# Gate and up products of a feed-forward layer: high and low parts of x streamed together, their sums added at eviction

### Which function is being tuned?

```python
def swiglu(h, w_gate_up, w_down):
    gu = h @ w_gate_up
    g, u = gu[..., :D_FF], gu[..., D_FF:]
    return (jax.nn.silu(g) * u) @ w_down

for l in range(DEPTH):
    ...
    x = x + swiglu(rms_norm(x, norm_ffn[l]), w_gate_up[l], w_down[l])
```

### What was edited?

`thi` and `tlo` become two halves of one tile, `both`. In every pair but the first, a gate or up product of high weights takes 512 columns, the 256 of the high and the 256 of the low x, into one bank; the low weights by high x are added to its first half. Gate and up so take two banks per chunk, and each has two partial sums. ScalarE copies the second halves to `small_gu`, VectorE adds the first halves into `gu`, and gate and up are read from there. In the first pair the products stay 256 columns wide, in another order. The products wait for the add of two chunks before, where they waited for the multiply by up.

```diff
--- before.py
+++ after.py
-        thi = sb("thi", [P, KC, SEQ], F32R)
-        tlo = sb("tlo", [P, KC, SEQ], F32R)
+        both = sb("both", [P, 2, KC, SEQ], F32R)
+        thi, tlo = both[:, 0], both[:, 1]
...
+        small_gu = [qkv[:, 0, 1536 + 512 * b:2048 + 512 * b].rearrange("p (j n) -> p j n", j=2) for b in range(2)]
+        gu = [qkv[:, 1, 512 + 512 * b:1024 + 512 * b].rearrange("p (j n) -> p j n", j=2) for b in range(2)]
...
+        small_out = signal("small_out", FCH)
+        gu_done = signal("gu_done", FCH)
...
+        def gu_banks(b, j):
+            return ps[:, 2 * b:2 * b + 2, 256 * j:256 * j + 256]
...
+                def small_step(pair, b):
+
+                    act.wait_ge(used[(U_FFN + b) % RING].sem, used_after(layer, U_FFN + b, pair))
+                    if not_first(pair):
+                        act.wait_ge(gu_done.sem, gu_done.at(layer, pair * 2 + b - 1))
+                    act.activation(small_gu[b], gu_banks(b, 1), ACT.Copy).then_inc(small_out.sem, 1)
+
                 def silu_step(pair, b):
 
                     act.wait_ge(gate_done.sem, gate_done.at(layer, pair * 2 + b + 1))
@@ -680,20 +696,26 @@
                     act.activation(silu_g[b], gate_n[b], ACT.Silu).then_inc(silu_done.sem, 1)
...
                 with act.Fori(1, PAIRS - 1) as i:
+                    small_step(i, 0)
                     silu_step(i, 0)
                     split_hi(layer, U_FFN, i + 1)
                     split_hi(layer, U_FFN + 2, i)
+                    small_step(i, 1)
                     silu_step(i, 1)
                     split_hi(layer, U_FFN + 1, i + 1)
...
-                dve.tensor_copy(rs_row, ps[:, 2, 0:SEQ]).then_inc(row_out.sem, 1)
+                dve.tensor_copy(rs_row, ps[:, 4, 0:SEQ]).then_inc(row_out.sem, 1)
                 dve.wait_ge(row_out.sem, row_out.at(layer, 1))
...
                 def gate_step(pair, b):
 
-                    dve.wait_ge(used[(U_FFN + b) % RING].sem, used_after(layer, U_FFN + b, pair))
+                    f = pair * 2 + b
+                    dve.wait_ge(small_out.sem, small_out.at(layer, f + 1))
+                    dve.tensor_tensor(gu[b], gu_banks(b, 0), small_gu[b], ALU.add).then_inc(gu_done.sem, 1)
+                    dve.wait_ge(gu_done.sem, gu_done.at(layer, f + 1))
                     if not_first(pair):
 
                         dve.wait_ge(silu_done.sem, silu_done.at(layer, pair * 2 + b - 1))
-                    dve.tensor_tensor(gate_n[b], ps[:, b, 0:256], rs_row, ALU.mult).then_inc(gate_done.sem, 1)
+                    dve.tensor_tensor(gate_n[b], gu[b][:, 0, :], rs_row, ALU.mult).then_inc(gate_done.sem, 1)
 
                 def glu_step(pair, b):
 
                     f = pair * 2 + b
                     dve.wait_ge(silu_done.sem, silu_done.at(layer, f + 1))
-                    dve.tensor_tensor(act_f[b], ps[:, b, 256:512], silu_g[b], ALU.mult).then_inc(glu.sem, 1)
+                    dve.tensor_tensor(act_f[b], gu[b][:, 1, :], silu_g[b], ALU.mult).then_inc(glu.sem, 1)
...
                     pe.wait_ge(hi_done[s].sem, hi_done[s].at(layer, fill(U_FFN + b, pair) + 1))
-                        pe.wait_ge(glu.sem, glu.at(layer, pair * 2 + b - 1))
-                    for j in range(2):
-                        acc = ps[:, b, 256 * j:256 * j + 256]
-                        for part, (w_part, x_part) in enumerate(((whi, thi), (wlo, thi), (whi, tlo))):
-                            if part == 1 and j == 0:
+                        pe.wait_ge(gu_done.sem, gu_done.at(layer, pair * 2 + b - 1))
+                        for j in range(2):
+                            bank = 2 * b + j
+                            for k in range(KC):
+                                a = (2 * k + j) * P
+                                pe.matmul(ps[:, bank, :], whi[s][:, a:a + P], both[:, :, k, :], start=(k == 0), stop=False)
+                            if j == 0:
                                 pe.wait_ge(lo_done[s].sem, lo_done[s].at(layer, fill(U_FFN + b, pair) + 1))
-                            if part == 2 and j == b == 0 and not not_first(pair):
-                                pe.wait_ge(t_lo.sem, t_lo.at(layer, 4 * X_FFN + 4))
+                            for k in range(KC):
+                                a = (2 * k + j) * P
+                                ins = pe.matmul(ps[:, bank, 0:256], wlo[s][:, a:a + P], thi[:, k, :], start=False,
+                                                stop=(k == KC - 1))
+                        ins.then_inc(used[s].sem, 1)
+                        return
+                    for part, (w_part, x_part) in enumerate(((whi, thi), (wlo, thi), (whi, tlo))):
+                        if part == 1:
+                            pe.wait_ge(lo_done[s].sem, lo_done[s].at(layer, fill(U_FFN + b, pair) + 1))
+                        if part == 2 and b == 0:
+                            pe.wait_ge(t_lo.sem, t_lo.at(layer, 4 * X_FFN + 4))
+                        for j in range(2):
+                            acc = ps[:, 2 * b + j, 0:256] if part < 2 else ps[:, 2 * b + j, 256:512]
                             for k in range(KC):
                                 a = (2 * k + j) * P
                                 ins = pe.matmul(acc, w_part[s][:, a:a + P], x_part[:, k, :],
-                                                start=(k == 0 and part == 0), stop=(k == KC - 1 and part == 2))
+                                                start=(k == 0 and part != 1), stop=(k == KC - 1 and part > 0))
                     ins.then_inc(used[s].sem, 1)
...
-                pe.matmul(ps[:, 2, 0:SEQ], ones[:], rs_diag, start=True, stop=True).then_inc(row_ps.sem, 1)
+                pe.matmul(ps[:, 4, 0:SEQ], ones[:], rs_diag, start=True, stop=True).then_inc(row_ps.sem, 1)
                 gate_up(0, 1)
```

More of the change, by code:

```diff
@@ L682, in _ @@
                 split_hi(layer, U_FFN + 2)
+                small_step(0, 0)
                 silu_step(0, 0)
                 split_hi(layer, U_FFN, 1)
+                small_step(0, 1)
                 silu_step(0, 1)
@@ L690, in _ @@
                     split_hi(layer, U_FFN + 2, i)
+                    small_step(i, 1)
                     silu_step(i, 1)
                     split_hi(layer, U_FFN + 1, i + 1)
+                small_step(PAIRS - 1, 0)
                 silu_step(PAIRS - 1, 0)
@@ L696, in _ @@
                 split_hi(layer, U_FFN + 2, PAIRS - 1)
+                small_step(PAIRS - 1, 1)
                 silu_step(PAIRS - 1, 1)
```

### Where does the old version spend its time?

One profiled execution on the slowest core, in us unless ns is written; L12 is line 12 of the kernel. 1 busy time (PEld: TensorE's weight loads), 2 busy tenths in 40 slices (PEclk: granted clock), 3 DMA queues, 4 the chain that ended last, 5 costly groups with the idle time before them and its releaser, 6 DMA issues.

```text
span 832.0 us, 11776 instructions
## 1 busy us (share of the span) xinstructions
PE 749.0 (90%) x4476; PEld 658.6 (79%) x4476; DVE 525.5 (63%) x890; ACT 350.2 (42%) x488; POOL 190.8 (23%) x107
## 2 busy tenths in 40 slices
PE   5989679988699999999989967899888999999997
PEld 4877458867589999999878755688677999999996
DVE  5699653577765656466566985555666566556553
ACT  5754354425423433343346525435344434343331
POOL 5058520352420000000231782106324000000000
PEclk9999758998899999999999987599868999999999
DMA  8844520043336557765477443101513457765651
GB/s 310 335 152 152 184 95 1 20 133 102 101 108 196 151 161 218 205 173 151 159 251 256 143 151 128 52 1 51 152 52 103 150 153 210 204 188 151 179 174 50
DMA packets 122654, 122.83 MB, mean 148 GB/s; under 512 B 2944, under 2 KB 95232, under 8 KB 122624
## 3 DMA queue, kind: packets, MB, share of 16 engines
q1 hardware_dynamic: 119744, 113.26, 44.8%
q0 software_dynamic: 2160, 7.87, 2.7%
q10 hardware_dynamic: 720, 1.32, 0.5%
HBM read 121.38 MB, written 1.05 MB: 147 GB/s over the span
## 4 chain that ended last, share of the span: by engine, by line
PE 65%; DVE 25%; ACT 4%; issue 2%; DMA 2%; POOL 1%; ACTq 0%; DVEq 0%; POOLq 0%
PE ps L1451 29%; PE ps L1153 8%; PE ps L1466 5%; PE ps L1467 5%; PE ps L1468 5%; DVE wlo L716 4%; PE ps L1223 3%; DVE ny L728 2%; DVE nt L727 2%; DVE lam_z L921 2%; PE ps L1239 2%; PE ps L1402 1%; DVE sq L911 1%; DVE xn L744 1%; DVE nv L731 1%
## 5 line engine op out<-in xcount | busy, mean ns | idle before, releaser
L716 DVE TENSOR_TENSOR wlo<-raw,whi 128x2048 fp32r<-128x2048 f32 x80 | 190.5, 2403 | 35.3 <-ACT whi L491 35.1
L491 ACT ACTIVATE whi<-raw 128x2048 fp32r<-128x2048 f32 (+1 forms) x108 | 200.1, 1873 | 28.9 <-PE ps L1153 15.8
L418 POOL TENSOR_TENSOR wlo<-raw,whi 128x2048 fp32r<-128x2048 f32 (+1 forms) x28 | 122.6, 4388 | 371.0 <-ACT whi L491 370.9
L680 ACT ACTIVATE qkv<-qkv 128x256 f32<-128x256 f32 x44 | 18.4, 418 | 236.3 <-DVE qkv L1062 236.3
L1451 PE MATMUL ps<-thi,whi 128*128 128x256 f32 x704 | 102.3, 289 | 1.4 <-ACT thi L496 1.4
L1451 PE MATMUL ps<-thi,wlo 128*128 128x256 f32 x704 | 101.4, 288 | 0.0
L1451 PEld LDWEIGHTS ps<-thi,whi 128*128 128x128 f32 x704 | 96.1, 197 | 5.3 <-ACT thi L496 2.0
L1451 PE MATMUL ps<-tlo,whi 128*128 128x256 f32 x704 | 98.9, 283 | 0.0
L1451 PEld LDWEIGHTS ps<-thi,wlo 128*128 128x128 f32 x704 | 93.7, 198 | 0.0
L1451 PEld LDWEIGHTS ps<-tlo,whi 128*128 128x128 f32 x704 | 91.1, 192 | 0.0
L1062 DVE TENSOR_TENSOR qkv<-ps,qkv 128x256 f32<-128x256 f32 x44 | 18.7, 424 | 95.9 <-PE ps L1451 95.9
(11 more groups left out here) (168 smaller groups left out, 963.4 us busy)
## 6 DMA issues: line engine op xcount, KB each, us to landing
raw<-in_w_gate_up SPq DMA_DIRECT2D x88, 512.0 KB, 5.4
raw<-in_w_in SPq DMA_DIRECT2D x24, 1024.0 KB, 5.2
raw<-in_w_down SPq DMA_DIRECT2D x22, 1024.0 KB, 5.0
raw<-in_w_out SPq DMA_DIRECT2D x8, 1024.0 KB, 5.2
raw<-in_w_mkv SPq DMA_DIRECT2D x4, 1024.0 KB, 5.5
xn<-in_mem POOLq DMA_DIRECT2D x2, 1024.0 KB, 6.2
raw<-in_w_mq SPq DMA_DIRECT2D x4, 512.0 KB, 3.4
raw<-in_w_mo SPq DMA_DIRECT2D x2, 1024.0 KB, 5.0
```

Source lines behind the costliest of these rows:

```text
L418: pool.tensor_tensor(wlo[s][:, 0:n], raw[s][:, 0:n], whi[s][:, 0:n].bitcast(F32), ALU.subtract)\
L491: act.activation(whi[s][:, 0:n], raw[s][:, 0:n], ACT.Copy).then_inc(hi_done[s].sem, 1)
L716: dve.tensor_tensor(wlo[s][:], raw[s][:], whi[s][:].bitcast(F32), ALU.subtract)\
```

### How long did it take before?

| | before |
|---|---|
| median time | 829.86 us (three runs, 828.04 to 837.52) |
| profiled execution, its own time | 833.84 us |
| its span | 832.0 us |
| TensorE matmul (PE) busy | 749.0 us, 90% |
| TensorE weight load (PEld) busy | 658.6 us, 79% |
| VectorE (DVE) busy | 525.5 us, 63% |
| ScalarE (ACT) busy | 350.2 us, 42% |
| GpSimd (POOL) busy | 190.8 us, 23% |
| chain of waits, share of TensorE | 65% |
| of it, gate and up products (line 1451) | 29% |

### What was expected?

TensorE was taken to bound the feed-forward part. To 829.9 us came 7.8 for nineteen pairs and 2.4 for the layers' ends, less 1 for steps that only save: 839.1 us, predicted as 839, range 832 to 845.

### Did it help?

Run time went up by 0.85%.

The kernel after the change took 836.44 us (median of 20 runs, 834.64 to 845.23) against 829.75 us before (20 runs, 826.46 to 837.52). The ratio is 1.0085, 95% interval 1.0057 to 1.0113: slower by 0.85%, some 7 us. 839 us had been forecast, in a range from 832 to 845.

What follows compares the result with a forecast made beforehand.

Steps and rivals of the forecast that it cites:

- What the wide products save: TensorE's gate and up products: 48 of 256 columns become 16 of 512 and 16 of 256, saving 0.17 us per step.
- The longer eviction: Ahead of the gate's multiply: ScalarE copy 0.69 us, VectorE add 0.68 us, with two handovers some 1.44 us.
- The stall per pair: Down step waiting for the down weights' low split: TensorE stalls 0.75 us per pair, net 0.41 us.
- The loop's slack of 0.91 us: Time between the end of the down weights' low split, 343.56, and the down step at 344.47 that waits for it.
- The end of each layer: Last down step waits for the activations alone: slack 0.24 us, so 1.2 us shows per layer, 2.4 in all.
- The sum: Whole kernel: 829.9 + 7.8 for nineteen pairs + 2.4 for layer ends − 1 = 839.1 us.
- the best chance: Whole kernel's time: slower by over 1% had chance 0.57, within 1% 0.36, faster by over 1% 0.07.
- steps that only save: Feed-forward steps taken to gain from the wide products without a stall: 1 us taken off the total.
- The strongest way to the other side: Copy and add overlap enough that low splits end inside the slack; 40 steps save 0.17 us each: 823 us.

### Why was the prediction nearly right, and where it missed?

The main cause of the loss is a new wait of TensorE. The copy and the add lengthened the way from the end of a chunk's products to the low split of the down weights from 7.43 to 8.79 us, and in each of the loops' 18 pairs the down step then waited 0.62 us for that split. With only the order of two splits changed, so that the down weights came first, these waits were gone and the kernel took 821.15 us in place of 836.44, all operations kept; before the change it took 829.05 beside it.

Point by point:

- **What the wide products save: right, a little small.** Forecast were 0.17 us a step from a spacing of 0.120 us for 256 columns and 0.229 for 512; a step without a wait fell from 8.50 to 8.30 us. The Trainium skill's "TensorE: Matmul & The Clock Gate", section "Back-to-back issue gap", puts the spacing of an isolated product at columns / 2.4 + 2.5 ns and says that in a stream of weight loads and products both set it. An estimate from this figure of the Trainium skill is 5.24 us for the old products of a step and 5.20 for the new, a gain of 0.04 us; this case's stream, with 0.120 and 0.229 us, doesn't agree with it, and its rows decide.
- **The longer eviction: right, with some luck.** Forecast were 1.44 us, from a copy of 0.69, an add of 0.68 and two handovers of 0.07 in all that no row had shown. Up to the gate's multiply it did become 1.44 us longer, from a copy of 0.60, an add of 0.69 and handovers of 0.15: two errors that cancel. At the end of the split 1.36 us were left.
- **The stall per pair: right in mechanism, its restart too small.** Forecast were 0.75 us of stall and 0.41 net a pair; the pair became 0.48 us longer. The forecast added 0.05 us for the handover from the split to the down step, for which no row stood. Measured were 0.14 us from the end of the split at 360.30 to the first down product at 360.44, and the second product then follows 0.10 us later than without a wait. Without the wait the step would have started at 354.10 + 5.55 = 359.65, before the last product ahead of it had ended (358.71 + 1.11 = 359.82), so it starts 0.79 us late though the trace shows 0.62 us of idle time. In all 0.89 us of stall (1.36 − 0.91 of slack + 0.20 for the earlier arrival + 0.14 + 0.10), less two savings of 0.20, give 0.49.
- **The first layer's last pair, counted as one of nineteen alike: it was not.** The loop's slack of 0.91 us was carried over to it, but there was none: TensorE already waited 1.22 us there before. That wait became 2.74 us, and the first seven down products behind it, at the lower clock, took 3.15 us (415.03 to 418.18) in place of 1.71 (413.85 to 415.56). The two waits, before and after:

```profile
413.85 0.49 PE L1466 MATMUL ps<-whi,ahi 128*128 128x512 f32 x1 [1.22 <-DVE wlo L716]
```

```profile
415.03 0.79 PE L1504 MATMUL ps<-whi,ahi 128*128 128x512 f32 x1 [2.74 <-DVE wlo L738]
```

- **The end of each layer: right for one layer of two.** Forecast were 1.2 us in both layers. In the second, the last down step waited 0.82 us for the low part of the activations; the time from the start of the down step ahead to the end of the kernel grew from 10.15 us (821.85 to 832.0) to 11.26 (821.94 to 833.2), by 1.1. In the first the down step ahead was itself so late that nothing waited.
- **The sum: 9.2 us forecast, 6.7 by the medians.** The measured time lies in the range, but the best chance had gone to a loss over 1%, and the loss is 0.85%. Added up in one profiled execution of each kernel, from its first gate product to its last down product in layer one and to the end in layer two, the feed-forward takes 194.3 + 197.2 us before and 199.9 + 202.3 us after, 10.7 us more. The 18 pairs of the loops, with three more steps that only save, make 8.2 of it, the last pair of layer one 2.9 and the end of layer two 1.1; the first pair of layer one took 1.5 us less: its second chunk's products began at a granted clock of 0.52 before (235.0 to 238.5) and of 1.00 after (232.2 to 235.7), and no run tried why. The 1 us that the forecast took off for steps that only save had no row behind it; the two such steps that it had left uncounted, those of layer two's last pair, are worth 0.4 us. So the terms that were forecast did come, a little larger in sum, and some 4 us less was lost outside. That the forecast came within 3 us of the measured time is in part luck.
- **Where the 4 us come from stays open.** The rest of the kernel, the median less the feed-forward of the one execution, comes to 438.3 us before and 434.2 after. In four kernels made from the one after it comes to 434.6 (the splits exchanged), 437.4 (products narrow again), 439.6 (neither copy nor add) and 439.5 (the copy made twice), with no relation to copy, add or wide products. In the two profiled executions themselves the largest part lies between the two feed-forwards, which took 215.19 us before and 208.55 after: TensorE was idle equally long there (30.2 and 30.1 us), but busy for 185.0 us at a mean granted clock of 0.85 before and for 178.4 us at 0.89 after. What set the clock there was not tried, and whether it is the same in the other executions is not shown.

The windows between the two feed-forwards, before and after (stretch: its length, busy time of the five engines with instruction counts, granted clock, DMA share, GB/s):

```profile
419.58:634.77 215.19, 184.98 (x917) 150.79 (x917) 143.57 (x293) 100.40 (x181) 82.38 (x40) 0.85 0.38 122
```

```profile
422.33:630.88 208.55, 178.41 (x916) 145.62 (x916) 143.20 (x293) 100.33 (x181) 81.48 (x40) 0.89 0.38 124
```

The starts and ends used for the feed-forward's sum, TensorE's timeline of before (layer one's first gate product and last down product, layer two's first gate product; the end is the span, 832.0):

```profile
225.32 2.07 PE L1451 MATMUL ps<-thi,whi 128*128 128x256 f32 x8 [0.69 <-ACT thi L496]
...
419.19 0.39 PE L1468 MATMUL ps<-whi,alo 128*128 128x512 f32 x1
...
634.77 2.08 PE L1451 MATMUL ps<-thi,whi 128*128 128x256 f32 x8 [0.69 <-ACT thi L496]
```

and of after (span 833.2):

```profile
222.44 3.78 PE L1489 MATMUL ps<-both,whi 128*128 128x256 f32 x16 [0.69 <-ACT both L503]
...
421.94 0.39 PE L1506 MATMUL ps<-whi,alo 128*128 128x512 f32 x1
...
630.88 2.18 PE L1489 MATMUL ps<-both,whi 128*128 128x256 f32 x16 [0.69 <-ACT both L503]
```

The strongest way to the other side that had been named, that the low splits still end inside the slack and the time falls to 823 us, is what the kernel with the splits exchanged did: 821.15 us. It was a matter of the order of two operations, not of the work in them. The same exchange was not run on the kernel before, whose loops have no wait for it to take away (TensorE is busy for all of the 102.00 us from 310 to 412).

### What carries over to other kernels?

What an operation added to an eviction costs was set here not by the load of its engine but by the slack of what stood behind it in the same queue: so follow the queue to the last thing that TensorE needs from it, here a weight split with 0.9 us to spare, and compare. When that slack is too short, look first at the order: what the busy engine needs soonest should stand first, which here turned a loss of 0.85% into a gain of 0.8% over the kernel before. And a slack read in the loop need not hold in the first and last pass, so each of them is worth reading: here it was 0.91 us in the loop, and in one last pass a wait of 1.22.

### What did the runs show of the hardware that had not been expected?

A low split that takes VectorE 2.29 us in the loop took 5.00 us in the first layer's last pair, while GpSimd ran a split of the next layer's weights. The two timelines of the kernel after:

```profile
409.89 5.00 DVE L738 TENSOR_TENSOR wlo<-raw,whi 128x2048 fp32r<-128x2048 f32 x1 [2.40 <-ACT whi L498]
```

```profile
408.14 4.61 POOL L425 TENSOR_TENSOR wlo<-raw,whi 128x2048 fp32r<-128x2048 f32 x1 [177.19 <-ACT whi L498]
```

GpSimd's ends at 412.75; from there to VectorE's end at 414.89 are 2.14 us, close to the 2.29 of a split alone, as if VectorE's had hardly moved until then. It was so before the change too, where the split took 4.78 us (408.93 to 413.71) and GpSimd's ended at 411.56, 2.15 us earlier. GpSimd's split takes 4.59 us where VectorE runs no split beside it (at 418.28), so it lost next to nothing. No run tried the two apart.

Behind the wait of 2.74 us that follows, TensorE's granted clock fell from 1.00 to 0.51, the 1.2 GHz level, and came back later. The windows of the kernel after (columns as in the windows above):

```profile
412.00:415.00 3.00, 0.29 (x3) 0.08 (x1) 3.00 (x2) 0.60 (x1) 0.74 (x1) 1.00 0.00 0
415.00:416.50 1.50, 1.47 (x4) 1.19 (x5) 0.98 (x3) 0.51 (x2) 0.00 (x0) 0.51 0.11 26
416.50:418.00 1.50, 1.50 (x5) 1.21 (x4) 1.08 (x3) 1.50 (x1) 0.00 (x0) 0.50 0.83 300
418.00:419.50 1.50, 1.50 (x7) 1.20 (x7) 0.00 (x0) 0.21 (x1) 1.22 (x1) 0.85 1.05 410
```

Behind the wait of 1.22 us in the same place of the kernel before, and behind those of 0.62 us in the loop, the clock stayed at 1.00. But the length of the wait alone does not decide it: in the kernel in which ScalarE made the copy twice the wait in this place was 3.22 us, and the clock stayed at 1.00 behind it:

```profile
418.90:422.14 3.24, 0.03 (x1) 0.00 (x1) 3.24 (x2) 1.08 (x2) 0.95 (x1) 1.00 0.00 0
422.14:423.64 1.50, 1.50 (x7) 1.24 (x8) 0.98 (x3) 0.54 (x2) 0.00 (x0) 1.00 0.43 30
```

So the slower products behind the wait of 2.74 us are no fixed part of the change's price.
